# The opening of a decoder step: the first block's gate ahead of the second block's norm, and one load for the small tables

### What is the reference?

```python
h = _rmsnorm(x, norm_mix_g)
proj = jnp.einsum('btd,dc->btc', h, w_in)
u, q, k, v, gate, f_low = jnp.split(proj, SPLITS, axis=-1)
...
log_f = jax.nn.log_sigmoid((jnp.einsum('btr,rk->btk', f_low, w_forget_up) + b_forget)) / GLA_GATE_NORM
...
cum = jnp.cumsum(gc, axis=3)
q_dec = qc * jnp.exp(cum)
k_inv = kc * jnp.exp(-cum)
scores = jnp.einsum('nbhid,nbhjd->nbhij', q_dec, k_inv) * causal
o_intra = jnp.einsum('nbhij,nbhjv->nbhiv', scores, vc)
```

### What does the change do?

The gate, q and k of block 0 are placed ahead of block 1's norm on TensorE, ScalarE and VectorE. Behind that norm come u, then block 1's gate, block 0's scores and transposed keys, block 1's q and k, and block 0's v, all ahead of the loop, which now begins with b = 0. GpSimd issues block 1's activations ahead of the u weights. Five small tables (gains, mask, inverse counts and two scales) are joined into one of 128 x 240 floats, loaded where the gains were.

```diff
@@ tables
-        gn, ones_bf, idb, mask, invc, glag, psc, id48, el = row([
-            ("gn", [128, 5, 8], F32), ...
+        tabs, ones_bf, idb, id48, el = row([
+            ("tabs", [128, 240], F32), ...
@@ sync_program
-            e.dma_start(out=gn[:], in_=gains).then_inc(*S.dma("gn", 0))
-            for dst, src in ((mask, c_mask), (invc, c_invcnt), (glag, gla_g), (psc, pscale), (wpf, w_poolT)):
-                e.dma_start(out=dst[:], in_=src).then_inc(*S.dma("consts", src.tensor.name))
+            e.dma_start(out=tabs[:], in_=tables).then_inc(*S.dma("gn", 0))
+            e.dma_start(out=wpf[:], in_=w_poolT).then_inc(*S.dma("consts", "w_poolT"))
@@ pe_program
             n(0)
             fl(0)
             z(0)
+            qk(0)
             n(1)
-            for b in range(-1, NBLK - 1):
+            u(0, 0)
+            u(0, 1)
+            fl(1)
+            z(1)
+            sc(0, 0)
+            sc(0, 1)
+            kt(0)
+            qk(1)
+            v(0, 0)
+            v(0, 1)
+            for b in range(NBLK - 1):
                 nx = b + 1
...
-                if b >= 0:
+                if b >= 1:
                     sc(b, 0)
                     sc(b, 1)
-                qk(nx)
+                    qk(nx)
@@ act_program
             root_x(0)
-            sqr_x(1)
             fl(0)
             gate_exp(0)
+            decays(0)
+            sqr_x(1)
             root_x(1)
-            decays(0)
-            for b in range(-1, NBLK - 1):
+            u(0, 0)
+            u(0, 1)
+            fl(1)
+            gate_exp(1)
+            decays(1)
+            v(0, 0)
+            v(0, 1)
+            for b in range(NBLK - 1):
@@ dve_program, k(b)
-                    v.wait_ge(*S.at("ps_full", ("sc", b - 1, 1)))
+                    v.wait_ge(*S.at("ps_full", ("sc", b - 1, 1) if b > 1 else ("kT", 0)))
@@ dve_program
             scan(0)
+            q(0)
+            k(0)
+            h(1)
+            scan(1)
+            masked(0, 0)
+            masked(0, 1)
+            kt(0)
+            q(1)
+            k(1)
             v.wait_ge(*S.at("consts", "w_poolT"))
...
-            for b in range(-1, NBLK - 1):
+            for b in range(NBLK - 1):
...
-                if b >= 0:
+                if b:
                     masked(b, 0)
                     masked(b, 1)
-                q(nx)
-                if b >= 0:
-                    state(b, 0)
-                k(nx)
-                if b >= 0:
-                    state(b, 1)
+                    q(nx)
+                state(b, 0)
+                if b:
+                    k(nx)
+                state(b, 1)
@@ pool_program
             load(wk[:], wi_k, "w_k")
+            load_x(1)
             load(wu_[:], wi_u, "w_u")
             load(idb[:], c_ident, "w_id")
-            load_x(1)
             load(wv[:], wi_v, "w_v")
```

More of the change, by code:

```diff
@@ L134, in write_program @@
     w_poolT = din("w_poolT", [128, 4, 128])
-    pscale = din("pscale", [128, 4])
-    gla_g = din("gla_g", [128, 4])
     w_out = din("w_out", [128, 8, 1024])
@@ L144, in write_program @@
     w_down = din("w_down", [NG, 128, 4, 1024])
-    gains = din("gains", [128, 5, 8])
+    tables = din("tables", [128, 240])
     c_ident = din("c_ident", [128, 128])
     c_id48 = din("c_id48", [48, 16])
-    c_mask = din("c_mask", [128, 128])
-    c_invcnt = din("c_invcnt", [128, 4, 16])
     y_p = dout("y_p", [128, 8 * TT])
@@ L184, in write_program @@
         xT = at("xT", [128, 8, TT], F32, 0)
-        gn, ones_bf, idb, mask, invc, glag, psc, id48, el = row([
-            ("gn", [128, 5, 8], F32), ("ones_bf", [128, 128], BF16), ("idb", [128, 128], BF16), ("mask", [128, 128], F32),
-            ("invc", [128, 4, 16], F32), ("glag", [128, 4], F32), ("psc", [128, 4], F32), ("id48", [48, 16], BF16),
+        tabs, ones_bf, idb, id48, el = row([
+            ("tabs", [128, 240], F32), ("ones_bf", [128, 128], BF16), ("idb", [128, 128], BF16), ("id48", [48, 16], BF16),
             ("el", [128, 2, 2, 2], F32)], 66048)
+        gn = tabs[:, 0:40].rearrange("p (a c) -> p a c", a=5)
+        mask, glag, psc = tabs[:, 40:168], tabs[:, 232:236], tabs[:, 236:240]
+        invc = tabs[:, 168:232].rearrange("p (g t) -> p g t", g=4)
         wout = at("wout", [128, 8, 1024], BF16, 68096)
@@ L1332, in masked @@
                     v.wait_ge(*S.at("ps_full", ("o", b - 1, c)))
-                e.tensor_tensor(out=scT[c][:].rearrange("p (h t) -> p h t", h=4), in0=ps, in1=mask[:].unsqueeze(1).broadcast_to([128, 4, 128]),
+                e.tensor_tensor(out=scT[c][:].rearrange("p (h t) -> p h t", h=4), in0=ps, in1=mask.unsqueeze(1).broadcast_to([128, 4, 128]),
                                 op=ALU.mult).then_inc(*S.inc("ps_out_dve", ("sc", b, c)))
@@ L1672, in pooled_rows @@
                     if b == 0:
-                        g_.wait_ge(*S.at("consts", "w_poolT"))
+                        g_.wait_ge(*S.at("gn", 0))
                         step(e.tensor_tensor(out=src[:, 16:32], in0=src[:, 16:32], in1=invc[:, gi, :], op=ALU.mult), gi, "short")
@@ L1810, in _consts @@
     id48[32:48] = np.eye(16)
-    return dict(c_ident=ident, c_id48=id48, c_mask=(j <= i).astype(np.float32), c_invcnt=invcnt)
+    return dict(c_ident=ident, c_id48=id48), (j <= i).astype(np.float32), invcnt
 def kernel(x_prompt, x_sample, state_pool, state_gla, cache_mem_k, cache_mem_v, mem_prompt,
@@ L1836 @@
     wi = rows(w_in[0])
+    consts, c_mask, c_invcnt = _consts()
     shared = dict(
@@ L1840 @@
         w_poolT=f(np.transpose(np.asarray(w_pool)[0], (2, 0, 1))),
-        pscale=f(np.asarray(pool_scale)[0].reshape(4, 128).T),
-        gla_g=f(np.asarray(gla_norm_g)[0].T),
         w_out=rows(w_out[0]), w_km=rows(w_km[0]), w_vm=rows(w_vm[0]), w_qm=rows(w_qm[0]), w_qmT=rows(np.asarray(w_qm[0]).T), w_om=rows(w_om[0]),
@@ L1845 @@
         w_down=f(np.stack([rows(np.asarray(w_down[0])[g * 512:(g + 1) * 512]) for g in range(NG)])),
-        gains=f(gains), **_consts())
+        tables=f(np.concatenate([gains.reshape(128, 40), c_mask, c_invcnt.reshape(128, 64), np.asarray(gla_norm_g)[0].T,
+                                 np.asarray(pool_scale)[0].reshape(4, 128).T], axis=1)), **consts)
     in_maps = []
```

### Where does the old version spend its time?

How to read it: one execution, slowest core, us unless ns; L and a number is a source line. 1 busy time by engine, 2 the same in 40 slices (tenths; PEclk the granted TensorE clock), 3 DMA queues, 4 the chain that set the end, 5 groups by cost and what they waited for, 6 DMA issues and landing times.

```text
span 952.7 us, 16969 instructions; the slowest of 8 cores (945.4 to 952.7 us)
## 1 busy us (share of the span) xinstructions
PE 879.4 (92%) x5975; PEld 527.8 (55%) x5975; DVE 421.8 (44%) x969; ACT 433.9 (46%) x774; POOL 165.7 (17%) x226
## 2 busy tenths in 40 slices
PE   1686999998899899999889999999999999999996
PEld 0474787786676544444335556655556556555564
DVE  2355745755645478776836212122221222223345
ACT  1353545655564555555354332533335332344543
POOL 4273516347555100000000000000000000000000
PEclk9997999999999999999979999999999999999999
DMA  8995164401113976576799004130044000001113
GB/s 171 209 209 94 38 153 80 134 23 67 51 42 58 152 195 162 171 199 170 185 153 158 1 1 90 25 65 1 1 89 85 5 1 1 1 1 79 78 78 124
DMA packets 25603, 85.75 MB, mean 90 GB/s; under 512 B 4240, under 2 KB 9648, under 8 KB 20528
## 3 DMA queue, kind: packets, MB, share of 16 engines
q0 software_dynamic: 10240, 46.22, 27.3%
q1 hardware_dynamic: 15280, 38.43, 11.6%
HBM read 113.34 MB, written 13.34 MB: 133 GB/s over the span
## 4 chain that ended last, share of the span: by engine, by line
PE 83%; DVE 5%; DMA 3%; ACT 3%; issue 3%; POOL 1%; DVEq 0%; ACTq 0%; POOLq 0%; SPq 0%
PE ps L355 78%; DMA xT<-xp 2%; DVE hT L1283 1%; PE ps L591 1%; ACT sq L862 1%; DMA Kt<-ck 1%; PE ps L715 1%; PE ps L828 1%; ACT ez L862 1%; POOL rst L1687 0%; ACT rst L862 0%; DVE junk L1283 0%; PE ps L396 0%; DVE cum L1303 0%; PE ps L433 0%
## 5 line engine op out<-in xcount | busy, mean ns | idle before, releaser
L355 PE MATMUL ps<-hfT,wup 128*128 128x452 bf16 (+1 forms) x1280 | 231.5, 342 | 2.1 <-DVE hfT L1283 2.1
L355 PE MATMUL ps<-a,wdn 128*128 128x452 bf16 (+1 forms) x1280 | 227.6, 337 | 0.0
L1627 DVE TENSOR_TENSOR xT<-ps,xT 128x452 f32<-128x452 f32 (+1 forms) x160 | 93.9, 587 | 297.2 <-PE ps L355 297.1
L355 PEld LDWEIGHTS ps<-hfT,wup 128*128 128x128 bf16 x1280 | 126.1, 99 | 103.5 <-issue 7.7
L355 PEld LDWEIGHTS ps<-a,wdn 128*128 128x128 bf16 x1280 | 124.2, 97 | 100.3
L862 ACT ACTIVATE rr<-ps 128x452 f32<-128x452 f32 (+1 forms) x160 | 82.2, 514 | 211.0 <-PE ps L355 210.4
L862 ACT ACTIVATE a<-rr 128x452 bf16<-128x452 f32 (+1 forms) x160 | 87.7, 548 | 15.0 <-ACT rr L862 0.4
L355 PE MATMUL ps<-ex,B 128*128 128x512 bf16 x256 | 61.5, 387 | 1.1 <-DVE ex L1512 1.1
L355 PE MATMUL ps<-hm,A 128*128 128x512 bf16 x256 | 58.0, 379 | 1.0 <-DVE hm L1283 1.0
L862 ACT ACTIVATE sq<-xT 128x1024 bf16<-128x1024 f32 (+1 forms) x39 | 45.3, 1200 | 22.5 <-DMA xT<-xp 21.1
L1283 DVE SCALAR_TENSOR_TENSOR junk<-Kt,qb 128x256 bf16<-128x256 f32 x128 | 45.6, 420 | 11.3 <-DMA Kt<-ck 5.9
(11 more groups left out here) (219 smaller groups left out, 1100.0 us busy)
## 6 DMA issues: line engine op xcount, KB each, us to landing
Kt<-ck SPq DMA_DIRECT2D x16, 1024.0 KB, 7.7
Vb<-cv POOLq DMA_DIRECT2D x16, 512.0 KB, 8.7
wup<-w_up POOLq DMA_DIRECT2D x8, 1024.0 KB, 11.6
wdn<-w_down POOLq DMA_DIRECT2D x8, 1024.0 KB, 15.4
y_p<-yH SPq DMA_DIRECT2D x8, 904.0 KB, 3.6
xT<-xp SPq DMA_DIRECT2D x4, 1024.0 KB, 10.1
xT<-xp POOLq DMA_DIRECT2D x3, 1024.0 KB, 32.1
wout<-w_out POOLq DMA_DIRECT2D x1, 2048.0 KB, 48.1
```

The costliest lines, as they stand in the source:

```text
L355: i = e.matmul(out, lhsT=lhs[k], rhs=rhs[k], start=k == 0, stop=k == len(lhs) - 1)
L1627: e.tensor_tensor(out=xv, in0=ps[:, 0:n_], in1=xv, op=ALU.add).then_inc(*S.inc("ps_out_dve", ("dn", p_, b, ct)))
```

### What were the times without the change?

| | before |
|---|---|
| time, median of 3 runs | 956.23 us (956.15 to 959.47) |
| time of the profiled execution | 954.26 us |
| its span on the slowest core (core 1) | 952.7 us |
| spans of all cores | 945.4 to 952.7 us |
| TensorE busy, share of the span | 879.4 us, 92% |
| TensorE busy from 0 to 20 us, 20 to 40, 40 to 60 | 4.05, 9.18, 17.11 us |
| TensorE busy from 100 to 120 us, 120 to 140 | 19.23, 20.00 us |
| granted TensorE clock from 0 to 60 us; 60 to 80; 80 to 100 | 1.00; 0.85; 0.80 |
| DMA share from 0 to 80 us, by 20 us | 0.85, 1.01, 0.99, 1.08 |

### What happened to the run time?

Change in run time: -1.2%.

| | before | after |
|---|---|---|
| time, median of 4 runs each | 956.65 us (956.15 to 959.47) | 945.11 us (943.64 to 947.03) |
| ratio, 95% interval | | 0.9875 (0.9848 to 0.9901) |
| time of the profiled execution, its span | 954.26, 952.7 us | 945.23, 943.7 us |
| TensorE busy, 0 to 20 and 20 to 40 us | 4.05, 9.18 us | 6.37, 17.64 us |

The change makes the kernel faster by 11.5 us in these runs. So the gain is some 10 us. Of the runs behind the medians and ratios in this document, 5 of 21 of the kernel before and 1 of 10 of the joined tables alone fell in a slower state of the chip (965.85 to 1081.4 us) and are left out.

What follows compares the result with a forecast made beforehand. The prediction took the arrival of the second block's activations to bound the kernel: 956.2 us less 9.5 (a 10.0 us earlier first u copy, less some 0.5) gives 946.7 us, range 943.5 to 950.8.

Steps and rivals of the forecast that it cites:

- Where the bound goes: Opening of the kernel: with block 1's activations loaded first, the u weights become the new bound, landing at about 28.3 us.
- When they land: Opening loads: u weights land at about 28.3 us, so the first u copy comes at 30.3 instead of 40.29, 10.0 earlier.
- The deduction of 0.5 us: Taken off the gain: some 0.5 us for the larger table before the first normalisation and slow matmuls after broken-up waits.
- The way to the other side: Moved TensorE stretch: short waits keep eight matmul groups at the lower pace, 11 us more, about 958 us; slower 0.04.
- Carrying to the end: From the first loop turn on the order is the old one, so the opening's shift should reach the kernel's end.
- The forecast gain of 9.5 us: Whole kernel: the first u copy's 10.0 us shift less some 0.5 us, from 956.2 to 946.7 us.

### Why was the prediction right, and where it was off?

**The cause.** The kernel is faster because the second block's activations no longer hold up the first block: they were loaded behind the u weights, and ScalarE, whose program had their squares ahead of the copy for the first block's gate, idled 15.63 us for them while TensorE did nothing for 13.56. After the change the gate product starts at 17.68 us instead of 30.82. Of the gain of 9.6 us (953.65 to 944.06 on one chip), about half is the swap of two loads: alone in the kernel before it took the time from 951.84 to 947.09 us on another chip, 4.8 us. The new order of the programs adds 2.5 us on top of the swap and the joined tables (946.61 to 944.06); without the swap, with the tables joined, it gives 952.26 - 949.66 = 2.6 us; on top of the swap with the tables apart it gives 947.09 - 945.98 = 1.1 us, which is not clear of the noise. The joined tables alone give nothing (952.26 against 951.84, ratio 1.0001). With the other two parts, putting them apart gave 945.98 us against 944.06, but on two chips: 1.9 us as it stands, some 4 if each is set against the kernel before on its chip (ratios 0.9945 and 0.99). So the parts don't simply add up, and the tables' share is the least certain of the three.

**Where the bound goes.** The prediction said that the u weights become the bound of the opening. They do: TensorE waits for them in the profile after, 1.20 us on the slowest core and 0.75 to 1.88 on all eight, and the chain of waits passes through their transfer.

**When they land.** The prediction put that at 28.3 us, since the activations and the u weights together are the same bytes in either order. This is the term that was mis-sized. They landed at 26.4 us on the slowest core and at 26.6 in the median (27.4 when timed again), so the first u copy came 11.7 us earlier on the slowest core (28.57 against 40.29) instead of the forecast 10.0. Why they landed earlier stays open. The joined tables are a candidate: packets under 512 B fell from 4240 to 3664 in the same 85.75 MB, and the 256 KB load that stands last on SyncE's queue landed 9 to 15 us after its issue with one table ahead of it, 18 to 23 with five small loads. But where both forms ran on one chip, the difference was small: the later of the two transfers was through at 27.7 us in two kernels with one table (the activations, by the start of their squares) and at 27.8 and 28.1 in two kernels with five loads (the u weights). So the chip, or the single execution, is a rival that no run excludes. The Trainium skill (DMA: Bandwidth & Descriptors, section "Issuing engines are not separate DMA queues") says that transfers issued from different engines run on the same 16 DMA engines and interleave; the traces fit that without proving it, in that with both queues loading, the DMA engines' mean share stood at 1.01 from 20 to 40 us before and the 256 KB on SyncE's queue took 21.2 us.

**The deduction of 0.5 us.** One half of it, that the larger table would delay the first normalisation, came to nothing: the joined table landed 7.7 us after its issue, at 9.8 us, and the first normalisation, which waited for ScalarE in both kernels, began at 12.47 us against 12.84 on the slowest cores. The other half, slow matmuls after short waits, is real: from the first u copy to the memory projection (the first product with the memory tokens, in the second turn of the loop) the slowest cores took 69.85 us before and 70.72 after. On the eight cores it was 69.2 to 70.0 us before; after, it was 69.6 on four cores and 70.7 to 71.6 on the other four.

**The way to the other side.** The prediction feared that many short waits would keep eight groups of products at TensorE's lower pace, for 11 us. In the first of them they did not: q took 3.60 us, as after the long idle before (3.62), then k 2.20 and u 3.65 for 32, which is the full pace. That the slow q products come from the clock isn't shown, as the granted clock reads 1.00 over them in both traces. But one wait later the fear came true in small. TensorE's timeline at the norm of the third block, before and then after, on the slowest core of each:

```profile
54.34 1.03 PE L355 MATMUL ps<-sq,ones_bf 128*128 128x256 bf16 x8 [2.29 <-ACT sq L862]
55.21 1.91 PE L355 MATMUL ps<-hT,wu__56 128*128 128x256 bf16 x16
```

```profile
42.52 1.79 PE L352 MATMUL ps<-sq,ones_bf 128*128 128x256 bf16 x8 [1.43 <-ACT sq L870]
44.11 2.87 PE L352 MATMUL ps<-hT,wu__52 128*128 128x256 bf16 x16
```

After the change TensorE idled 1.43 us there on all eight cores. On four of them the granted clock from 42 to 47 us was 0.66 to 0.72, and the 16 u products took 2.87 to 3.56 us; on the other four it was 1.00, and they took 1.91, as on all eight before. Those four slow cores are the four that took 70.7 to 71.6 us to the memory projection, and the slowest core is one of them. The same showed more strongly without the load swap, where the first 32 u products took 4.4 to 5.5 us, and with the tables apart, where they took 5.3 on four cores.

**Carrying to the end.** That the shift would reach the end was right in the medians: behind the start of the memory projection all kernels take 838.7 to 839.4 us, and the projection moved from 109.6 to 98.9. The slowest cores, which set the time, took 842.6 us there before and 844.4 after.

**What the sum didn't split.** The prediction told the program's order first and the load swap as its companion, and gave no share to either. The runs give the swap about twice the share of the program's order (4.8 and 2.5 us). The time forecast, 946.7 us, was 1.6 us above the measured 945.11, and that it came so close is in part luck: on the slowest cores of the two profiles the first u copy came 1.7 us earlier than forecast, while 0.9 us were lost between it and the memory projection and 1.8 us behind that. The forecast gain of 9.5 us was measured as 11.5 at first and 9.6 when timed again.

### What carries over to other kernels?

Where an engine idles for a transfer while others have landed and wait for use, look first at the order of issue: moving one load was worth 4.8 us by itself, and reordering the programs 2.5 us on top of it and of the joined tables. Then move what doesn't need the transfer ahead of the wait in every engine's program, and read where the wait goes: without the swap it only moved, from 13.56 us ahead of the gate to 6.09 us ahead of the next norm. Reading one late milestone on every core, and the time behind it, tells whether an early gain is kept. Here the medians kept it, and half of the cores lost 1 to 2 us of it to a lower clock on the way.

### What was not expected of the hardware?

A wait of one to three microseconds can be followed by a lower clock on some cores and not on others that run the same program. When the five small loads were put back into the changed kernel, four cores waited 1.94 to 2.66 us for the u weights and were then granted 0.68 of the clock over the u products: part of them at the lower level of 1.2 GHz, the rest at 2.4, and 5.29 to 5.32 us instead of 3.65. The four others, behind waits of 1.68 to 2.33 us, took 3.65, so that the same program differed by about 1.6 us from core to core. In the change itself a wait of 1.43 us for ScalarE's squares of the third block, the same on all eight cores, was followed by a granted clock of 0.66 to 0.72 on four cores and of 1.00 on four, while in the kernel before the same products ran at the full pace behind a wait of 2.29 us. So the length of the last wait alone does not tell which core falls. The Trainium skill (TensorE: Matmul & The Clock Gate, section "HAM oscillation — how this bites in real kernels") describes a clock that falls in waits for transfers between short bursts of matmuls, so that the next burst starts slow; the four cores with 0.68 agree, and the four beside them show no such fall.
